# Two tiles instead of one for the sample group's SSM states

### What does this kernel compute?

```python
def step(s, inp):
    st, dec = inp
    return dec[..., None, None] * s + st, s
s_final, s_in = lax.scan(step, s0..., (states, chunk_decay))
y_off = jnp.einsum('bclgn,bcgrpn,bcgrl->bclgrp', c_, s_in, jnp.exp(acum))
y = (y_diag + y_off)
```

### What does the change do?

The tiles s0A, s0T_bf and Bm exist twice, and sequence b uses tile b % 2; each tile has its own semaphore for its loads, and each s0A tile its own for its stores. The first s0A tile is still yg. To make room, ynT is no longer a tile of its own but the same memory as sz (and the token-major copy csout, which lay in ynT, lies there too), with one common record of reads and writes. The order in which operations are recorded is unchanged.

```diff
@@ -288,13 +288,13 @@
     hT = A.alloc("hT", [128, 8, 512], BF16)
     xbc_c = A.alloc("xbc_c", [128, 16, 512], BF16)
     sz = A.alloc("sz", [128, 8, 512], BF16)
-    ynT = A.alloc("ynT", [128, 8, 512], BF16)
+    ynT = sz
     csout = ynT
     dtT = A.alloc("dtT", [16, 512], F32)
     R_hT = Res("hT")
     R_xc = [Res(f"xc{m}") for m in range(16)]
     R_sz = Res("sz")
-    R_yn = Res("ynT")
+    R_yn = R_sz
     R_dt = Res("dtT")
     sT = A.alloc("sT", [128, 16, 64], F32)
     sT_bf = A.alloc("sT_bf", [128, 16, 64], BF16)
@@ -332,9 +332,9 @@
     tmpS = A.alloc("tmpS", [128, 4, 64], F32)
     SSDP_END = A.off
     A.off = SSDP0
-    s0A = yg
-    s0T_bf = A.alloc("s0T_bf", [128, 16, 64], BF16)
-    Bm = A.alloc("Bm", [128, 4, 128], BF16)
+    s0A = [yg, A.alloc("s0A1", [128, 8, 128], F32)]
+    s0T_bf = [A.alloc(f"s0T_bf{i}", [128, 16, 64], BF16) for i in range(2)]
+    Bm = [A.alloc(f"Bm{i}", [128, 4, 128], BF16) for i in range(2)]
     da_exp = nc.alloc_sbuf_tensor_at("da_exp_alias", [128, 16, 64], F32, offset=RC_OFF)
     cdA = A.alloc("cdA", [128, 8, 16], F32)
     csx = A.alloc("csx", [128, 16, NS, 3], F32)
@@ -348,11 +348,11 @@
     R_MT = [Res("MT0"), Res("MT1")]; R_cd = Res("cd")
     R_yg = Res("yg"); R_dt1 = R_yg; R_dt2 = R_yg; R_acc = [Res("acc0"), Res("acc1")]; R_ysq = Res("y_sq"); R_gv = Res("g_v"); R_diagD = Res("diagD"); R_grstd = Res("g_rstd")
     R_sT = [Res(f"sT{g}") for g in range(4)]; R_sTbf = [Res(f"sTbf{g}") for g in range(4)]; R_tmpS = Res("tmpS")
-    R_s0A = R_yg; R_s0T = Res("s0T_bf"); R_Bm = Res("Bm"); R_daexp = Res("da_exp"); R_cdA = Res("cdA")
+    R_s0A = [R_yg, Res("s0A1")]; R_s0T = [Res("s0T0"), Res("s0T1")]; R_Bm = [Res("Bm0"), Res("Bm1")]; R_daexp = Res("da_exp"); R_cdA = Res("cdA")
     R_csx = Res("csx"); R_css = Res("css")
-    s0A_sem = P.new_sem("s0A_sem"); s0T_sem = P.new_sem("s0T_sem"); cs_sem = P.new_sem("cs_sem"); cs_sem2 = P.new_sem("cs_sem2")
+    s0A_sem = [P.new_sem("s0A_sem0"), P.new_sem("s0A_sem1")]; s0T_sem = [P.new_sem("s0T_sem0"), P.new_sem("s0T_sem1")]; cs_sem = P.new_sem("cs_sem"); cs_sem2 = P.new_sem("cs_sem2")
     SSD_RES = [R_dtok, R_datok, R_nacum, R_Btok, R_xdt, R_xdtd, R_cbm] + R_rc + R_r2 + R_Eoff + R_Cp + R_E + R_MT + [R_cd, R_diagD,
-               R_yg, R_ysq, R_gv, R_grstd] + [R_tmpS, R_s0A, R_s0T, R_Bm, R_daexp, R_cdA, R_csx, R_css]
+               R_yg, R_ysq, R_gv, R_grstd] + [R_tmpS, R_s0A[1]] + R_s0T + R_Bm + [R_daexp, R_cdA, R_csx, R_css]
     A.off = SSD0
     m1 = A.alloc("m1", [128, 8, 512], BF16)
     vT = A.alloc("vT", [128, 8, 512], BF16)
@@ -376,7 +376,7 @@
     assert max(MIX_END, FFN_END) <= 229376, (MIX_END, FFN_END)
     print("SBUF: overlay base", OV, "FFN_END", FFN_END, "SSD0", SSD0, "SSD_END", SSD_END, "POST_END", POST_END)
 
-    osem = {n: P.new_sem("o_" + n) for n in ("cs", "csc", "yg", "s0A", "x")}
+    osem = {n: P.new_sem("o_" + n) for n in ("cs", "csc", "yg", "s0A0", "s0A1", "x")}
     setup_sem = P.new_sem("setup_sem")
     R_out = Res("out_dummy")
 
@@ -974,25 +974,26 @@
                  reads=[R_daexp, R_rc[0], R_r2[0], R_const], writes=[BANK[5]], inc=(j == 7))
         P.op("act", lambda e: e.activation(out=cdA[:], in_=cdA_ps, func=AF.Exp), reads=[BANK[5]], writes=[R_cdA])
         for b in range(NS):
-            P.op("pool", lambda e, b=b: e.dma_start(out=s0T_bf[:].rearrange("p a b -> p (a b)"), in_=s0T_in[l, b]), writes=[R_s0T], dma_sem=s0T_sem)
-            P.op("sp", lambda e, b=b: e.dma_start(out=s0A[:], in_=s0A_in[l, b].rearrange("(j p) n -> p j n", p=128)), writes=[R_s0A], dma_sem=s0A_sem)
+            q = b % 2
+            P.op("pool", lambda e, b=b, q=q: e.dma_start(out=s0T_bf[q][:].rearrange("p a b -> p (a b)"), in_=s0T_in[l, b]), writes=[R_s0T[q]], dma_sem=s0T_sem[q])
+            P.op("sp", lambda e, b=b, q=q: e.dma_start(out=s0A[q][:], in_=s0A_in[l, b].rearrange("(j p) n -> p j n", p=128)), writes=[R_s0A[q]], dma_sem=s0A_sem[q])
             for h in range(16):
                 j, half = h // 2, h % 2
                 yb = 2 + (j // 4)
-                P.op("pe", lambda e, h=h, j=j, half=half, b=b: e.matmul(y_ps[64 * half:64 * half + 64, j, 8 * b:8 * b + 8], lhsT=s0T_bf[:, h, :],
+                P.op("pe", lambda e, h=h, j=j, half=half, b=b, q=q: e.matmul(y_ps[64 * half:64 * half + 64, j, 8 * b:8 * b + 8], lhsT=s0T_bf[q][:, h, :],
                      rhs=Cp_all[:, h, 8 * b:8 * b + 8], start=False, stop=(b == NS - 1), skip_group_check=True),
-                     reads=[R_s0T, R_Cp[h // 4]], writes=[BANK[yb]], inc=(h == 15))
-            P.op("dve", lambda e, b=b: e.tensor_scalar(out=Bm[:], in0=B_tok[:], scalar1=ind_f[:, b:b + 1], scalar2=None, op0=ALU.mult),
-                 reads=[R_Btok, R_const], writes=[R_Bm])
+                     reads=[R_s0T[q], R_Cp[h // 4]], writes=[BANK[yb]], inc=(h == 15))
+            P.op("dve", lambda e, b=b, q=q: e.tensor_scalar(out=Bm[q][:], in0=B_tok[:], scalar1=ind_f[:, b:b + 1], scalar2=None, op0=ALU.mult),
+                 reads=[R_Btok, R_const], writes=[R_Bm[q]])
             sn_ps = psum[:, 0:1024].rearrange("p (j f) -> p j f", j=8)
             for j in range(8):
-                P.op("pe", lambda e, j=j: e.matmul(sn_ps[:, j, :], lhsT=xdtd[:, 2 * j:2 * j + 2, :].rearrange("p a b -> p (a b)"), rhs=Bm[:, j // 2, :], start=True, stop=True),
-                     reads=[R_xdtd, R_Bm], writes=[BANK[j // 4]], inc=(j % 4 == 3))
-            P.op("dve", lambda e, b=b: e.tensor_tensor(out=s0A[:], in0=s0A[:], in1=cdA[:, :, b:b + 1].to_broadcast([128, 8, 128]), op=ALU.mult),
-                 reads=[R_s0A, R_cdA], writes=[R_s0A])
-            P.op("dve", lambda e: e.tensor_tensor(out=s0A[:], in0=s0A[:], in1=sn_ps, op=ALU.add), reads=[R_s0A, BANK[0], BANK[1]], writes=[R_s0A])
-            P.op("sp", lambda e, b=b: e.dma_start(out=ssm_s_out[l, b].rearrange("(j p) n -> p j n", p=128), in_=s0A[:]),
-                 reads=[R_s0A], writes=[R_out], dma_sem=osem["s0A"])
+                P.op("pe", lambda e, j=j, q=q: e.matmul(sn_ps[:, j, :], lhsT=xdtd[:, 2 * j:2 * j + 2, :].rearrange("p a b -> p (a b)"), rhs=Bm[q][:, j // 2, :], start=True, stop=True),
+                     reads=[R_xdtd, R_Bm[q]], writes=[BANK[j // 4]], inc=(j % 4 == 3))
+            P.op("dve", lambda e, b=b, q=q: e.tensor_tensor(out=s0A[q][:], in0=s0A[q][:], in1=cdA[:, :, b:b + 1].to_broadcast([128, 8, 128]), op=ALU.mult),
+                 reads=[R_s0A[q], R_cdA], writes=[R_s0A[q]])
+            P.op("dve", lambda e, q=q: e.tensor_tensor(out=s0A[q][:], in0=s0A[q][:], in1=sn_ps, op=ALU.add), reads=[R_s0A[q], BANK[0], BANK[1]], writes=[R_s0A[q]])
+            P.op("sp", lambda e, b=b, q=q: e.dma_start(out=ssm_s_out[l, b].rearrange("(j p) n -> p j n", p=128), in_=s0A[q][:]),
+                 reads=[R_s0A[q]], writes=[R_out], dma_sem=osem["s0A%d" % q])
 
     def final_stage():
         for k in range(5):
```

### What did one profiled run look like?

The page is one execution under the profiler, slowest core; times in us unless marked ns, Lnnn a source line. Parts: engine busy times, 40 slices in busy tenths (PEclk is TensorE's granted clock), DMA queues, the critical chain, the costliest instruction groups (busy, mean ns, idle before and its releaser), DMA issues.

```text
span 6031.8 us, 69613 instructions; the slowest of 8 cores (5984.9 to 6031.8 us)
## 1 busy us (share of the span) xinstructions
PE 4281.2 (71%) x22766; PEld 2071.5 (34%) x23104; DVE 2109.2 (35%) x3672; ACT 1528.4 (25%) x2931; POOL 895.8 (15%) x1206
## 2 busy tenths in 40 slices
PE   2887857667586841588889898575767767138987
PEld 1443423223232331344335443232323333134533
DVE  1112154545445442211222213455454545222222
ACT  2102052424224120210222213233241523003032
POOL 0000022131313210000000000313131121010000
PEclk9999977869596965699999999695968868568998
DMA  5453615436161655545333344160715336473434
GB/s 125 77 99 69 113 32 87 68 53 102 21 110 24 111 106 118 102 78 95 63 67 59 57 73 71 33 115 8 126 29 92 63 56 113 112 133 59 74 56 105
DMA packets 195540, 475.66 MB, mean 79 GB/s; under 512 B 15690, under 2 KB 86090, under 8 KB 195086
## 3 DMA queue, kind: packets, MB, share of 16 engines
q0 software_dynamic: 114336, 415.61, 39.9%
q1 hardware_dynamic: 80852, 55.56, 3.0%
HBM read 858.83 MB, written 27.85 MB: 147 GB/s over the span
## 4 chain that ended last, share of the span: by engine, by line
PE 54%; DMA 15%; DVE 12%; ACT 10%; issue 7%; POOL 1%; SPq 1%; DVEq 0%; ACTq 0%; POOLq 0%
PE psum L400 46%; DMA ws<-w_in 5%; DMA ws<-ffn_w_gu 3%; PE psum L867 3%; DVE yg L632 3%; DMA yg<-s0A_in 3%; DMA ssm_s_out<-yg 2%; ACT hT_st L511 2%; DVE MT L877 1%; ACT Eoff L869 1%; POOL rhs_cum L863 1%; PE psum L502 1%; PE psum L902 1%; ACT n_sq L500 1%; DVE E_t L870 1%
## 5 line engine op out<-in xcount | busy, mean ns | idle before, releaser
L400 PE MATMUL psum<-hT_st,ws 128*128 128x512 bf16 (+1 forms) x6896 | 1343.7, 354 | 106.1 <-DMA ws<-ffn_w_gu 76.4
L400 PE MATMUL psum<-hT,ws 128*128 128x512 bf16 (+2 forms) x5114 | 1083.9, 368 | 364.8 <-DMA ws<-w_in 120.9
L400 PEld LDWEIGHTS psum<-hT_st,ws 128*128 128x128 bf16 x7040 | 637.8, 99 | 804.5 <-issue 181.0
L400 PEld LDWEIGHTS psum<-hT,ws 128*128 128x128 bf16 (+1 forms) x5200 | 490.6, 105 | 937.1 <-issue 524.6
L565 DVE TENSOR_TENSOR hid<-f_sg,psum 128x512 bf16<-128x512 f32 (+1 forms) x440 | 267.0, 608 | 1121.2 <-PE psum L400 1104.6
L400 PE MATMUL psum<-hid,wdq 128*128 128x512 bf16 (+1 forms) x3459 | 644.6, 346 | 3.6
L563 ACT ACTIVATE f_sg<-psum 128x512 f32<-128x512 f32 (+1 forms) x440 | 234.6, 533 | 1186.5 <-PE psum L400 1180.9
L400 PEld LDWEIGHTS psum<-hid,wdq 128*128 128x128 bf16 x3520 | 314.3, 98 | 330.5 <-issue 0.5
L387 POOL DMA_DIRECT2D ws<-w_in x320 | 169.7, 531 | 1372.0 <-PE psum L400 1305.3
L632 DVE SCALAR_TENSOR_TENSOR yg<-xbc_pre,xbcv,yg 128x512 f32<-128x512 f32 (+1 forms) x480 | 317.4, 671 | 128.9 <-ACT xbc_pre L615 51.2
L902 PE MATMUL psum<-MT,xdt_tok 128*64 128x128 bf16 x544 | 103.5, 308 | 361.6 <-DVE cd L883 256.3
(11 more groups left out here) (148 smaller groups left out, 4274.7 us busy)
## 6 DMA issues: line engine op xcount, KB each, us to landing
ws<-w_in POOLq DMA_DIRECT2D x320, 512.0 KB, 6.6
ws<-ffn_w_gu POOLq DMA_DIRECT2D x176, 512.0 KB, 6.9
wdq<-ffn_w_down POOLq DMA_DIRECT2D x64, 704.0 KB, 6.8
ws<-w_ada POOLq DMA_DIRECT2D x72, 512.0 KB, 8.2
ws<-w_out_ssd POOLq DMA_DIRECT2D x40, 512.0 KB, 7.3
ws<-w_out_sc POOLq DMA_DIRECT2D x40, 512.0 KB, 7.2
ws<-w_o POOLq DMA_DIRECT2D x40, 512.0 KB, 6.4
yg<-s0A_in SPq DMA_DIRECT2D x32, 512.0 KB, 4.7
```

The lines of the kernel that those rows point to most:

```text
L400: e.matmul(o, lhsT=a, rhs=b, start=st, stop=sp),
```

### How long did it take before?

| what | value |
|---|---|
| time, median of 2 runs | 6091.26 us (6015.45 and 6167.06) |
| profiled execution, time | 6033.31 us |
| profiled execution, span of the slowest core | 6031.8 us (cores 5984.9 to 6031.8) |
| busy: PE, DVE, ACT, POOL | 4281.2, 2109.2, 1528.4, 895.8 us |
| chain that ended last | PE 54%, DMA 15%, DVE 12%, ACT 10%, issue 7% |
| of it, state load (yg<-s0A_in) | 3% |
| of it, state store (ssm_s_out<-yg) | 2% |

### What was expected?

The sample tile's state loop was taken as bound by a per-sequence chain of load, arithmetic and store landing; 2.1 us saved in each of 30 rounds, about 63 us, took about 6020 to 5957 us, range 5905 to 6035.

### Did it help?

Change in run time: -1.0%.

| | before | after |
|---|---|---|
| time, lowest to highest run | 6007.14 to 6042.54 us | 5939.75 to 5970.31 us |
| ratio, with its 95% interval | 1 | 0.9898 [0.9873, 0.9923] |
| profiled execution, mean of the eight cores' spans | 6002.2 us | 5931.7 us |
| first to last multiply of the state loop, mean of 8 cores, layer 1 and 2 | 175.2, 177.5 us | 139.1, 137.5 us |
| last multiply to the multiply by sz (L941), layer 1 and 2 | 6.2, 6.4 us | 2.9, 2.5 us |

The ratio is about 61 us of 6016 (46 to 76 by the interval).

What follows compares the result with a forecast made beforehand.

Steps and rivals of the forecast that it cites:

- The load waits no longer for the store to land: Sample tile's state loop: with two s0A tiles each round loses at most 2.9 us, 87 us over 30 rounds.
- The round itself: State loop, one sequence's load, multiply and add, and store: about 10.6 us from one round, about 10.8 by the medians.
- Some 0.8 us a round is given back: State loop: the load now runs beside the store's data, taking back about 0.8 us a round, estimated between zero and 2.9.
- The rival, that the load waits out the whole store: State loop: load queues behind the store in the same rings, nothing is won, 6035 us; no chance of its own given.
- The load doesn't overlap the arithmetic: State loop, SyncE: load b+1 stands behind store b, which waits for the add, and leaves 0.38 us after it.
- Doubling the transposed tile and the mask frees nothing: State loop: s0T_bf and Bm are prepared inside the wait for the state load, so doubling them frees nothing on the chain.
- Sharing one memory for sz and ynT: z projection waits for small conv-state stores, perhaps 1 us in four places; nothing inside a chunk, since VectorE orders those anyway.
- The sum that was made, 63 us: State loop in both layers: a net gain of 2.1 us a round over 30 rounds, about 63 us.

### Why was the prediction right?

The main cause of the measured gain, a ratio of 0.9898 or about 61 us, is that the store of a sequence's state has left the chain that bounds the state loop: 15 waits of SyncE for that store in a layer, 45.8 us on one core, are gone, and the loop over the 16 sequences fell from 175.2 and 177.5 us to 139.1 and 137.5. It is the second state tile that does it. With one state tile again and all else as changed, the loop took 176.0 and 177.5 us and the kernel 6025.2; with only the state tile doubled, 136.5 and 135.2 us and 5944.8 on the same chip. The forecast of 5957 us lies among the measured 5939.75 to 5970.31, but not because each of its terms was right.

**The load waits no longer for the store to land, at most 2.9 us a round, 87 us in all: right.** The loop became 76 us shorter in its 30 rounds, 2.5 us a round. The round itself was put at 10.8 us from medians and is 11.7 in the mean, mostly because one load in each layer, which meets four weight loads that GpSimd issues at the same time, takes some 17 us; that changes nothing in the difference that was forecast.

**Some 0.8 us a round is given back because the load runs beside the store's data: right in kind, too large.** It was 2.9 - 2.5 = 0.4 us on average, 11 us in place of 24; the loads themselves, summed from issue to multiply, took 84.2 and 83.6 us a layer before and 91.5 and 90.0 after, 14 us more. The rival, that the load waits out the whole store, did not come: the median load took 4.9 us on the slowest core after, where the median before was 4.7. Some 8 of the 14 us aren't the store's at all: the loop's second load took 9.1 us in the mean, where it was 5.1 before and 5.2 in the kernel without the doubled transposed tile; with that tile doubled, three transposed loads run around it. That kernel's loop was some 2.5 us a layer shorter. Against this, the load that meets the weight loads got 5 us shorter in the two layers (17.0 to 14.4 us each). The other loads lost some 11 us in all, 0.4 a round, an estimate from these means.

**The load doesn't overlap the arithmetic, since it stands behind the store on SyncE: right.** After the change SyncE still waits for VectorE's add ahead of every store, 157.3 us in one layer's loop. With the load of the next sequence put ahead of the store on SyncE the loop fell further, to 114.5 and 118.1 us. It fell by less than the order alone would give (85 to 110 us had been expected); the stores beside the loads then took about 6 us instead of 3.3, and with two tiles the next load has to wait for them.

**Doubling the transposed tile and the mask frees nothing: right.** Without the second state tile they brought nothing, as the 176.0 and 177.5 us say.

**Sharing one memory for sz and ynT costs about 1 us in four places, and nothing inside a chunk: the step that was mis-sized.** It costs 6.7 and 7.0 us in the sample tile of the two layers, and no wait for the conv-state store is seen in the prompt tiles. The first silu of the z projection came 12.0 and 12.3 us after the first conv-state store was issued, against 5.3 before; with the token-major copy in other memory, and sz and ynT still shared, it was 5.3 and 5.1 again. The prediction called the stores small and said nothing of their order. They are issued one after another, each waiting for the one before, because the helper records all outputs under one dummy; on one core the first took 6.07 us beside weight loads, with the DMA engines busy 0.88 of the time, the others 2.15 and 2.31 at 0.18 and 0.29. Issued together, the lag was still 9.5 and 9.9 us, so some 2.5 us of the cost is the order and the rest one landing. No run isolates what the sharing costs inside a chunk; the stages' sum of -69 us leaves little for it beside the 70.5 by which the mean span fell.

**A term was left out.** The multiply by sz that follows the loop writes yg, from which the last store read before. That store is now the second tile's, and the way from the last multiply by the decay to it fell from 6.2 and 6.4 us to 2.9 and 2.5, some 7 us in all.

The sum that was made, 63 us, thus came out near the 69 that the stages show, because its errors cancel: 13 us too much taken back, 7 us left out, 14 us of cost of the shared memory, which was named at 4 and not subtracted. That is luck: that the two-layer total lies within the interval of the measured 61 us doesn't make the single terms right.

### What carries over to other kernels?

A second buffer takes off the chain only the wait that the buffer imposed. Look next at the order in which the issuing engine sees the operations: a load that stands behind a store which waits for the arithmetic can't run beside that arithmetic. When memory for the buffer is won by laying two tiles together, find the transfers that still read one of them when the other is first written, and take their landing times from the trace with all that runs beside them; here that gave back 14 of about 83 us. And look past the median: one transfer that meets a burst of others, as the load beside four weight loads here, can cost as much as several rounds.

### What did the runs show of the hardware?

A 512 KB load issued right behind a 512 KB store from the same engine landed in 4.9 us by the median, where it took 4.7 after the store had landed (slowest cores; 4.7 to 5.2 against 4.5 to 5.1 over the eight). The reverse was not so cheap: a store issued some 0.5 us after a load landed in 5.9 to 6.3 us by the median, where it took 3.3 with no state load ahead of it. A 128 KB store took 2.15 to 2.31 us with the DMA engines busy 0.18 to 0.29 of the time, and 6.07 beside weight loads, with a busy share of 0.88. And a 512 KB load that left within 2.5 us of the first of four 512 KB weight loads, which another engine issued within about 2 us, took 17.0 us in the mean from its issue to its use, and 14.4 when it left 5 to 9 us behind the first of them.
